# Handing sixteen expert rows from TensorE to ScalarE and GpSimd in one stage of a streaming-encoder step

## Chip, cores and metric

The kernel runs on one core of a Trainium2 chip. The metric is the device time of one execution in microseconds (us), as the median of several runs. The engines are TensorE (PE in the profile; PEld is its weight load), VectorE (DVE), ScalarE (ACT), GpSimd (POOL) and SyncE (SP). Sixteen DMA engines move data between HBM and the on-chip memory SBUF. Each engine works through its own queue in order, and the queues meet only at semaphores: a `wait_ge` holds a queue until a count is reached, a `then_inc` raises it when an instruction is done.

## What is computed

One layer over 640 tokens: five tiles of 128 (tile 0 holds the running streams, tiles 1 to 4 the new one). The first half of the layer is a gated mixer with matrix products. The second half retrieves experts, and it is where the change lies. For each token, 8 heads score 128 + 128 keys and keep 16 experts each of 16384, so each token has 128 experts. With the row u of an expert comes an activation, with its row v the output:

```python
g = jax.nn.softmax(top_s, axis=-1)
u = u_tab[eidx]
act = jax.nn.gelu(jnp.einsum("thkd,td->thk", u, xb))
coef = (g * act)
return jnp.einsum("thk,thkd->td", coef, v_tab[eidx])
```

The result is added to x, and a final RMSNorm follows.

## The kernel before

**Slots.** A tile has 128 slots (`SLOTS`), one for each expert of its tokens. For tiles 0, 3 and 4 (`SPARSE`) each slot is one gather: GpSimd issues an indirect DMA (line 614) that puts, for each of the 128 tokens, the 8 KB row `u|v` of its expert into one of six places of `ring` (`RING = 6`), 1 MB in all. The slots of the three tiles are numbered in a row; tile 3 has slots 128 to 255. Below, k counts the slots within tile 3.

**What one slot takes.** VectorE forms the dot product of u with the tile's normalised rows `h2` (`dot`, line 892; the product overwrites u). ScalarE makes the gelu (line 1181) and multiplies by the softmax weight, which gives `coef` (line 1185). Then v must be weighed by `coef`, one number per token, and added up. Two ways exist. `by_vector(s)` names the slots that VectorE weighs straight into x (`add_v`, line 912). All others go to TensorE: ScalarE makes a diagonal matrix of the coefficients (`diag`, line 1192), and TensorE multiplies it with v into the PSUM sum `accY` (`weigh`, line 1476), which the profile shows as four matmul records a slot. The sum is added to x later (`take`).

**When a place comes free.** The gather for slot k + 6 goes into the place of slot k. GpSimd therefore waits, in `freed`, for the engine that reads v last: `vadds` for VectorE's slots, `vdone` for TensorE's. GpSimd issues the gathers strictly in the order of `GATHERS`.

**The other retrieval.** Tiles 1 and 2 (`DENSE`) use no gathered v. A table `cm` of coefficients is made for half of the experts at a time, and then blocks of v are streamed and multiplied with it (line 1461). Making the table is a *filling*: for every 8 tokens VectorE writes one-hot rows (`one_hot`, lines 952 and 954), ScalarE scales them (line 1206), TensorE multiplies them (`fill`, line 1450), and ScalarE copies the product out (line 1214). VectorE may be two batches ahead of TensorE's `filled`. There are 32 such batches in a filling, and two fillings in the program.

**The order.** One list, `ORDER`, made by `weave`, sets the program order of every engine. In the first filling it alternates: a dot per slot for k = 0 to 63 of tile 3, a filling batch for about every second dot, and the pieces of eight rounds of key search for tile 4 (lines 817 to 882, mostly VectorE). All 64 of these slots go to TensorE. Behind the filling come slots 64 to 127, weighed by VectorE, with the first 64 blocks of v.

Of the kernel before, what the change touches and what calls it, by code (L numbers as in the profile page):

```python
# [8 lines left out]
ALU = mybir.AluOpType  # L9
ACT = mybir.ActivationFunctionType  # L10
# [3 lines left out]
D = 1024  # L14
# [11 lines left out]
SLOTS = HEADS * TOPK  # L26
# [17 lines left out]
X_PLACE = [0, 1, 2, 3, 0]  # L44
# [4 lines left out]
SPARSE = [0, 3, 4]  # L49
# [120 lines left out]
ORDER = weave()  # L170


def by_vector(s):


    t, k = divmod(s, SLOTS)
    if t == 0:
        return k < SLOTS // 2 and k % 2 == 1
    return k >= SLOTS // 2 or (t == 2 and k % 5 in (1, 3))


WHOLE = len(SPARSE) * SLOTS
ON_PE = [sum(not by_vector(k) for k in range(s + 1)) for s in range(WHOLE)]
ON_DVE = [s + 1 - ON_PE[s] for s in range(WHOLE)]


GATHERS = [("whole" if item[0] == "dot" else "u", item[1]) for item in ORDER if item[0] in ("dot", "udot")]


def ring_places():  # L190
    place, lay, begun, at = {}, {}, {}, 0
    for g in GATHERS:
        n = 2 if g[0] == "whole" else 1
        assert at % n == 0
        begun[at] = begun.get(at, 0) + 1
        place[g] = (at, begun[at], lay.get(at + n - 1))
        for h in range(at, at + n):
            lay[h] = g
        at = (at + n) % (2 * RING)
    return place  # L200


PLACE = ring_places()
# [83 lines left out]
def hybrid_layer(nc, x_all, cols, conv_state, lru_state, w_in, w_out, w_q, ws_t, w_a, w_i, keys_t, rows, experts,  # L287
                 y_all, v_rows, state_sample, state_prompt):
    with ExitStack() as ctx:
        def sb(name, shape, dt=F32):  # L290
            return ctx.enter_context(nc.sbuf_tensor(name, [P] + shape, dt))

        def sem(name):
            return ctx.enter_context(nc.semaphore(name))

        ring = sb("ring", [RING, 2 * D])
# [22 lines left out]
        xt = sb("xt", [4, D])  # L319
# [45 lines left out]
        coef = sb("coef", [8])  # L365
# [4 lines left out]
        left = pick[:, 512:1024].rearrange("p (h k) -> p h k", h=2)  # L370
# [59 lines left out]
        gat = [sem(f"gathered{r}") for r in range(2 * RING)]  # L430
        udots = sem("udots")
        vadds = sem("vadds")
        prep_step = sem("prep_step")
        zd_done = sem("zd_done")
        prepared = sem("prepared")
# [11 lines left out]
        coefs = sem("coefs")  # L447
# [71 lines left out]
        def freed(eng, g):  # L519

            kind, s = g
            if kind == "u":
                eng.wait_ge(udots, s + 1)
            elif by_vector(s):
                eng.wait_ge(vadds, ON_DVE[s])
            else:
                eng.wait_ge(vdone, ON_PE[s])

        def half(g):
            at = PLACE[g][0]  # L530
            return ring[:, at // 2, at % 2 * D:at % 2 * D + D]
# [42 lines left out]
        @block.gpsimd  # L574
        def _(pool):
            nc.gpsimd.memset(eps[:], EPS).then_inc(eps_set, 1)
            nc.gpsimd.memset(ident[:], 0.0).then_inc(pool_set, 1)
            pool.wait_ge(pool_set, 1)
            nc.gpsimd.affine_select(out=ident[:], in_=ident[:], compare_op=ALU.not_equal, fill=1.0, base=0,
                                    pattern=[[-1, P]], channel_multiplier=1).then_inc(pool_set, 1)  # L580
            nc.gpsimd.iota(ids[:, 0:P], [[1, P]], 0, 0).then_inc(pool_set, 1)
            nc.gpsimd.memset(ones[:], 1.0).then_inc(pool_set, 1)
            nc.gpsimd.memset(ws_s, 0.0).then_inc(pool_set, 1)
            nc.gpsimd.memset(wab[:], 0.0).then_inc(pool_set, 1)
            nc.gpsimd.memset(wib[:], 0.0).then_inc(pool_set, 1)
            nc.gpsimd.memset(last_p[:], 0.0).then_inc(pool_set, 1)
            pool.wait_ge(pool_set, 5)
            for b in range(NB):
                pool.dma_start(ws_s[b * NT:(b + 1) * NT, :, b * NT:(b + 1) * NT],
                               ws_t[0:NT, :, 0:NT]).then_inc(ws_in, 16)  # L590
            pool.dma_start(g_ffn[:], rows[0:1, 0:D].to_broadcast([P, D])).then_inc(rows_in, 16)
            pool.dma_start(keys[:], keys_t).then_inc(rows_in, 16)
            pool.dma_start(g_fin[:], rows[0:1, D:2 * D].to_broadcast([P, D])).then_inc(rows_in, 16)
            pool.dma_start(ws[:], ws_t).then_inc(wsp_in, 16)
            for spatial, loaded, count in ((ws_s, ws_in, 16 * NB), (ws[:], wsp_in, 16)):
                pool.wait_ge(loaded, count)
                nc.gpsimd.affine_select(out=spatial, in_=spatial, compare_op=ALU.is_ge, fill=0.0, base=0,
                                        pattern=[[0, GROUPS], [1, P]], channel_multiplier=-1).then_inc(pool_set, 1)

            for g in GATHERS:  # L600
                kind, s = g
                at, _, lay = PLACE[g]
                t, k = SPARSE[s // SLOTS] if kind == "whole" else DENSE[s // SLOTS], s % SLOTS
                f = FRONT_OF[t]
                per = SLOTS // ROUNDS[f]
                if k % per == 0:
                    pool.wait_ge(idx_ready, ROUND_BASE[f] + k // per + 1)
                    pool.sem_inc(pool_held, 1)
                if lay:
                    freed(pool, lay)  # L610
                    pool.sem_inc(pool_held, 1)
                index = bass.IndirectOffsetOnAxis(ap=idc[:, IDX_PLACE[t], k:k + 1], axis=0)
                if kind == "whole":
                    nc.gpsimd.indirect_dma_start(ring[:, at // 2], None, experts, index).then_inc(gat[at], 16)  # L614
                else:
                    nc.gpsimd.indirect_dma_start(half(g), None, halves, index).then_inc(gat[at], 16)  # L616

        @block.vector
        def _(v):
# [286 lines left out]
            def add_v(s):  # L906
                t = SPARSE[s // SLOTS]
                x = xt[:, X_PLACE[t]]
                v.wait_ge(coefs, s + 1)
                if ON_DVE[s] > 1:  # L910
                    v.wait_ge(vadds, ON_DVE[s] - 1)
                V.scalar_tensor_tensor(out=x, in0=ring[:, PLACE["whole", s][0] // 2, D:2 * D],  # L912
                                       scalar=coef[:, s % 8:s % 8 + 1], in1=x, op0=ALU.mult, op1=ALU.add
                                       ).then_inc(vadds, 1)
# [52 lines left out]
            def take(t):  # L967
                n = SPARSE.index(t)
                x = xt[:, X_PLACE[t]]
                v.wait_ge(vdone, ON_PE[SLOTS * (n + 1) - 1])  # L970
                v.wait_ge(vadds, ON_DVE[SLOTS * (n + 1) - 1])
                V.tensor_tensor(x, x, accY[:].rearrange("p a b -> p (a b)"), ALU.add).then_inc(y_taken, 1)
# [36 lines left out]
        def _(a):  # L1009
            A = nc.scalar  # L1010
# [167 lines left out]
            def gelu(s):  # L1178
                a.wait_ge(dots, s + 1)
                e, k = s % 8, s % SLOTS  # L1180
                A.activation(ge[:, e:e + 1], zt[:, e:e + 1], ACT.Gelu_apprx_tanh).then_inc(egelu, 1)  # L1181
                a.wait_ge(egelu, s + 1)
                if s >= 8 and by_vector(s - 8):
                    a.wait_ge(vadds, ON_DVE[s - 8])
                A.activation(coef[:, e:e + 1], ge[:, e:e + 1], ACT.Copy,  # L1185
                             scale=gc[:, IDX_PLACE[SPARSE[s // SLOTS]], k:k + 1]).then_inc(coefs, 1)
                if not by_vector(s):
                    n = ON_PE[s]
                    a.wait_ge(coefs, s + 1)
                    if n > DIAGS:  # L1190
                        a.wait_ge(vdone, n - DIAGS)
                    A.activation(diag[:, (n - 1) % DIAGS], ident[:], ACT.Copy, scale=coef[:, e:e + 1]  # L1192
                                 ).then_inc(diags, 1)
# [64 lines left out]
        def _(t):  # L1258
# [204 lines left out]
                ins.then_inc(blocks, 1)  # L1463

            def weigh(s):
                if by_vector(s):
                    return
                n, k = ON_PE[s], s % SLOTS
                first = k == 0
                final = not any(not by_vector(o) for o in range(s + 1, s - k + SLOTS))  # L1470
                if first and s:
                    t.wait_ge(y_taken, s // SLOTS)
                t.wait_ge(diags, n)
                place = PLACE["whole", s][0] // 2
                for j in range(2):
                    ins = T.matmul(accY[:, j], diag[:, (n - 1) % DIAGS], ring[:, place, D + j * 512:D + (j + 1) * 512],  # L1476
                                   start=first, stop=final)
                ins.then_inc(vdone, 1)
# [70 lines left out]
```

## Time and profile before

| what | value |
|---|---|
| median of three runs | 1841.43 us (1837.32 to 1843.55) |
| profiled execution, own time | 1844.83 us |
| span in the profile | 1842.6 us |
| PE busy | 1470.5 us, 80% |
| DVE busy | 1464.2 us, 79% |
| ACT busy | 635.5 us, 34% |
| POOL busy | 783.0 us, 42% |

The table is an average over stages with different limits. The first filling runs from 952.2 us (the first dot of tile 3) to about 1142.5 us (the last filling batch). A busy row counts the spans of instructions; on DVE neighbouring spans overlap by 0.08 us or so.

### The profile page before, as it was taken

What the parts mean: (1) busy time and instruction counts of PE and PEld (TensorE: products, weight loads), DVE (VectorE), ACT (ScalarE), POOL (GpSimd) and SP (SyncE); (2) the same over time, 40 slices, a digit from 0 to 9 for tenths busy, and PEclk for the clock granted to TensorE, in tenths of its full rate; (3) what the DMA queues carried; (4) which work ended last, traced back from release to release, by engine and by line L of the source; (5) the groups of instructions that cost most, each with busy time, mean ns of one, the idle gap of its engine ahead of it and who ended that gap; (6) DMA issues with size and microseconds to landing.
All of it is one profiled execution on the core that took longest, in us unless ns stands there. A gap on an engine that the chain in (4) does not pass through costs nothing.

```text
span 1842.6 us, 17478 instructions
## 1 busy us (share of the span) xinstructions
PE 1470.5 (80%) x4706; PEld 797.9 (43%) x4706; DVE 1464.2 (79%) x2979; ACT 635.5 (34%) x1935; POOL 783.0 (42%) x667
## 2 busy tenths in 40 slices
PE   6799796666666651976868999899998888999997
PEld 5485343433333210733745555333334555433332
DVE  1278788999998969769999989997667989766665
ACT  4335534222222221250037877221114667311111
POOL 2023233475776668748733334322222444422220
PEclk9899898887777785988979999999999888999999
DMA  9389999899999999999979989999998999999996
GB/s 353 144 325 409 373 353 375 317 376 381 399 379 394 365 409 371 392 344 366 406 277 331 344 313 350 418 417 417 417 417 335 362 351 370 400 417 417 417 417 250
DMA packets 146482, 675.78 MB, mean 367 GB/s; under 512 B 15216, under 2 KB 15472, under 8 KB 97232
## 3 DMA queue, kind: packets, MB, share of 16 engines
q0 software_dynamic: 92832, 538.39, 74.8%
q1 hardware_dynamic: 50496, 132.68, 18.7%
q10 hardware_dynamic: 3056, 3.61, 0.6%
q8 instruction: 37, 0.61, 0.1%
q14 instruction: 61, 0.50, 0.1%
HBM read 671.61 MB, written 3.01 MB: 366 GB/s over the span
## 4 chain that ended last, share of the span: by engine, by line
DMA 30%; PE 29%; DVE 21%; issue 10%; ACT 7%; POOL 2%; ACTq 0%; DVEq 0%; POOLq 0%; SPq 0%
DMA arena<-experts 20%; DMA ring<-experts,idc 10%; PE accY L1476 7%; PE pb L1461 7%; DVE ring L903 6%; PE pb L1281 4%; DVE ring L892 4%; PE pb L1290 2%; PE pb L1450 2%; ACT arena L1206 2%; PE pq L1407 2%; PE pb L1299 2%; DVE arena L952 2%; PE pb L1306 2%; POOL ring L616 1%
## 5 line engine op out<-in xcount | busy, mean ns | idle before, releaser
L614 POOL DMA_INDIRECT ring<-experts,idc x384 | 445.7, 1161 | 892.3 <-DVE xt L912 393.3
L1476 PE MATMUL accY<-ring,diag 128*128 128x512 f32 x792 | 458.9, 715 | 217.9 <-ACT diag L1192 217.6
L892 DVE CUSTOM_DVE_ANT_0 ring<-ring,h 128x1024 f32<-128x1024 f32 x384 | 466.6, 1222 | 194.3 <-DMA ring<-experts,idc 193.5
L1461 PE MATMUL pb<-arena 128*128 128x512 f32 x1024 | 473.0, 607 | 21.0 <-DMA arena<-experts 14.4
L616 POOL DMA_INDIRECT ring<-experts,idc x256 | 327.1, 1278 | 121.4 <-issue 76.0
L1181 ACT ACTIVATE ge<-zt 128x1 f32<-128x1 f32 x384 | 76.7, 200 | 790.9 <-DVE zt L892 789.3
L1476 PEld LDWEIGHTS accY<-ring,diag 128*128 128x128 f32 x792 | 160.3, 220 | 431.8 <-ACT diag L1192 294.5
L1461 PEld LDWEIGHTS pb<-arena 128*128 128x128 f32 x1024 | 186.3, 191 | 306.1 <-issue 196.4
L912 DVE SCALAR_TENSOR_TENSOR xt<-ring,coef,xt 128x1024 f32<-128x1024 f32 x186 | 238.4, 1282 | 6.5 <-ACT coef L1185 6.4
L1407 PE MATMUL pq<-arena 128*128 128x256 f32 (+1 forms) x768 | 153.2, 360 | 8.8 <-ACT arena L1176 4.7
L903 DVE CUSTOM_DVE_ANT_0 ring<-ring,arena 128x1024 f32<-128x1024 f32 x128 | 152.9, 1220 | 8.5 <-DMA ring<-experts,idc 7.9
L903 DVE CUSTOM_DVE_ANT_0 ring<-ring,h 128x1024 f32<-128x1024 f32 x128 | 151.5, 1221 | 8.1 <-DMA ring<-experts,idc 7.0
L1206 ACT ACTIVATE arena<-arena,qT 128x64 f32<-128x64 f32 x512 | 129.1, 334 | 80.5 <-DVE arena L954 80.5
L1450 PEld LDWEIGHTS pb<-arena 128*128 128x128 f32 x1024 | 131.6, 201 | 40.5 <-issue 31.6
L1407 PEld LDWEIGHTS pq<-arena 128*128 128x128 f32 x768 | 134.2, 204 | 34.4 <-issue 19.8
L1450 PE MATMUL pb<-arena 128*128 128x64 f32 x1024 | 128.1, 281 | 3.9 <-ACT arena L1206 3.9
L1185 ACT ACTIVATE coef<-ge,gc 128x1 f32<-128x1 f32 x384 | 113.3, 295 | 12.6
L952 DVE TENSOR_TENSOR arena<-iota,qT 128x1024 f32<-128x1024 f32 x64 | 78.1, 1221 | 14.7 <-PE pb L1450 14.7
L1192 ACT ACTIVATE diag<-ident,coef 128x128 f32<-128x128 f32 x198 | 79.6, 402 | 6.5
L1271 PE MATMUL pb<-ident,arena 128*128 128x128 f32 x100 | 18.9, 362 | 74.2 <-ACT arena L1044 53.5
L1281 PE MATMUL pb<-arena 128*128 128x256 f32 (+1 forms) x384 | 74.3, 357 | 3.3 <-ACT arena L1051 3.3
L1290 PE MATMUL pb<-arena 128*128 128x512 f32 x144 | 66.1, 616 | 6.3 <-ACT arena L1093 6.3
(174 smaller groups left out, 1123.8 us busy)
## 6 DMA issues: line engine op xcount, KB each, us to landing
arena<-experts SPq DMA_DIRECT2D x128, 512.0 KB, 15.1
arena<-w_q SPq DMA_DIRECT2D x12, 2048.0 KB, 19.5
arena<-w_in SPq DMA_DIRECT2D x11, 2048.0 KB, 20.7
ring<-experts,idc POOLq DMA_INDIRECT x640, 9.2
arena<-w_out SPq DMA_DIRECT2D x4, 2048.0 KB, 21.0
ring<-w_out SPq DMA_DIRECT2D x2, 2048.0 KB, 21.6
xt<-x_all SPq DMA_DIRECT2D x5, 512.0 KB, 13.5
y_all<-xt ACTq DMA_DIRECT2D x5, 512.0 KB, 3.5
```

What stands on the lines that cost most here:

```text
L614: nc.gpsimd.indirect_dma_start(ring[:, at // 2], None, experts, index).then_inc(gat[at], 16)
L616: nc.gpsimd.indirect_dma_start(half(g), None, halves, index).then_inc(gat[at], 16)
L892: V.tensor_tensor_reduce(out=half(g), in0=half(g), in1=h2[:], scale=1.0, scalar=0.0, op0=ALU.mult, op1=ALU.add, accum_out=zt[:, s % 8:s % ...
L903: V.tensor_tensor_reduce(out=half(g), in0=half(g), in1=h, scale=1.0, scalar=0.0, op0=ALU.mult, op1=ALU.add, accum_out=zd[:, u:u + 1]).then ...
L912: V.scalar_tensor_tensor(out=x, in0=ring[:, PLACE["whole", s][0] // 2, D:2 * D], scalar=coef[:, s % 8:s % 8 + 1], in1=x, op0=ALU.mult, op1 ...
L952: V.tensor_tensor(hot2[:, k % 2], iota[:].unsqueeze(1).to_broadcast([P, BATCH, P]), idT[:, 1, a].unsqueeze(2).to_broadcast([P, BATCH, P]), ...
L1206: ins = A.activation(hot1[:, k % 2, i], hot1[:, k % 2, i], ACT.Copy, scale=idT[:, 2, n * BATCH + i:n * BATCH + i + 1])
L1281: ins = T.matmul(pflat[:, o:o + w], wt[:, c, m * P:(m + 1) * P], hT[:, c, 0:w], start=c == 0, stop=c == DC - 1)
L1407: ins = T.matmul(pq[:, q * w:(q + 1) * w], wt[:, c, o:o + P], h2T[:, c, 0:w], start=c == 0, stop=c == DC - 1)
L1450: ins = T.matmul(pb[:, k % 4, i * BLOCKS:(i + 1) * BLOCKS], hot2[:, k % 2, i], hot1[:, k % 2, i], start=True, stop=True)
L1461: ins = T.matmul(pb[:, 2 * j + k], cm[:, i, j * P:(j + 1) * P], vring[:, n % VRING, k * 512:(k + 1) * 512], start=i == 0, stop=i == BLOCKS ...
L1476: ins = T.matmul(accY[:, j], diag[:, (n - 1) % DIAGS], ring[:, place, D + j * 512:D + (j + 1) * 512], start=first, stop=final)
```

## The change

In the first filling, the sixteen slots with k = 1, 5, 9, ..., 61 leave TensorE (`by_pool`). For them ScalarE makes no diagonal. It multiplies the gathered v by `coef` in place (an activation over 128x1024), and GpSimd then adds the weighed row to x (a `tensor_tensor` over 128x1024). The place in the ring comes free when that add is done (`padds`). GpSimd's queue is now `POOL_ORDER`: the adds stand among the gathers, each behind the third gather that follows the slot's own `mix` entry in `ORDER`. VectorE's first add into the same x (slot 64) waits for all sixteen. The second filling keeps its division.

```diff
+def by_pool(s):
+    t, k = divmod(s, SLOTS)
+    return t == 1 and k < SLOTS // 2 and k % 4 == 1
+def by_pe(s):
+    return not by_vector(s) and not by_pool(s)
...
+def pool_order():
+    made, held = [], []
+    for item in ORDER:
+        if item[0] in ("dot", "udot"):
+            made.append(("whole" if item[0] == "dot" else "u", item[1]))
+            held = [(left - 1, add) for left, add in held]
+            while held and held[0][0] <= 0:
+                made.append(held.pop(0)[1])
+        if item[0] == "mix" and by_pool(item[1]):
+            held.append((3, ("add", item[1])))
+    return made + [add for _, add in held]
...
             elif by_vector(s):
                 eng.wait_ge(vadds, ON_DVE[s])
+            elif by_pool(s):
+                eng.wait_ge(padds, ON_POOL[s])
             else:
                 eng.wait_ge(vdone, ON_PE[s])
...
+            def add_weighed(s):
+                x = xt[:, X_PLACE[SPARSE[s // SLOTS]]]
+                pool.wait_ge(weighed, ON_POOL[s])
+                if ON_POOL[s] > 1:
+                    pool.wait_ge(padds, ON_POOL[s] - 1)
+                nc.gpsimd.tensor_tensor(x, x, ring[:, PLACE["whole", s][0] // 2, D:2 * D], ALU.add).then_inc(padds, 1)
...
                 v.wait_ge(coefs, s + 1)
+                if s == 3 * SLOTS // 2:
+                    v.wait_ge(padds, ON_POOL[s])
...
-                if not by_vector(s):
+                if by_pool(s):
+                    v_row = ring[:, PLACE["whole", s][0] // 2, D:2 * D]
+                    a.wait_ge(coefs, s + 1)
+                    A.activation(v_row, v_row, ACT.Copy, scale=coef[:, e:e + 1]).then_inc(weighed, 1)
+                if by_pe(s):
                     n = ON_PE[s]
...
             def weigh(s):
-                if by_vector(s):
+                if not by_pe(s):
                     return
```

On GpSimd, from the first gathers of tile 3 on, the program before held only gathers (`udots` frees places of the tiles before, `vdone` those of TensorE's slots):

```order
L614 DMA ring<-experts,idc 128x2048 [waits idx_ready,udots]
L614 DMA ring<-experts,idc 128x2048 [waits udots] x5
L614 DMA ring<-experts,idc 128x2048 [waits vdone] x10
L614 DMA ring<-experts,idc 128x2048 [waits idx_ready,vdone]
L614 DMA ring<-experts,idc 128x2048 [waits vdone] x15
```

In the same place of the changed program GpSimd's queue reads as follows (line 646 is the gather, 655 the add):

```order
L646 DMA ring<-experts,idc 128x2048 [waits idx_ready,udots]
L646 DMA ring<-experts,idc 128x2048 [waits udots] x5
L655 TENSOR_TENSOR xt<-xt,ring 128x1024 [waits weighed]
L646 DMA ring<-experts,idc 128x2048 [waits vdone]
L646 DMA ring<-experts,idc 128x2048 [waits padds]
L646 DMA ring<-experts,idc 128x2048 [waits vdone] x2
L655 TENSOR_TENSOR xt<-xt,ring 128x1024 [waits padds,weighed]
```

The add of slot 1 stands between the gathers of slots 5 and 6, that of slot 5 between those of slots 9 and 10, and so on: the gather of slot k + 5, which waits for TensorE's slot k - 1 alone, now stands behind the add of slot k.

On ScalarE, slots 0 and 1 of the stage and the first filling batch stood like this before:

```order
L1181 ACTIVATE ge<-zt 128x1 [waits dots]
L1185 ACTIVATE coef<-ge,gc 128x1 [waits egelu]
L1192 ACTIVATE diag<-ident,coef 128x128 [waits vdone,coefs]
L1206 ACTIVATE arena<-arena,qT 128x64 [waits hot_done]
L1206 ACTIVATE arena<-arena,qT 128x64 x7
```

The same place after the change, for slot 1 and the batch behind it:

```order
L1228 ACTIVATE ge<-zt 128x1 [waits dots]
L1232 ACTIVATE coef<-ge,gc 128x1 [waits egelu]
L1237 ACTIVATE ring<-ring,coef 128x1024 [waits coefs]
L1257 ACTIVATE arena<-arena,qT 128x64 [waits hot_done]
L1257 ACTIVATE arena<-arena,qT 128x64 x7
```

The weighing stands where the diagonal stood, ahead of the batch's scaling. VectorE's order is the same in both programs, and TensorE's lacks the sixteen slots' matmuls.

## Rows read from the trace of the kernel before

**Rows 1.** Busy us (instructions) by engine: the first filling; slots 64 to 127 behind it.

```profile
core 0: us, PE busy (x) PEld busy (x) DVE busy (x) ACT busy (x) POOL busy (x), PEclk, DMA share, GB/s
952.20:1142.50 190.30, 172.49 (x760) 107.40 (x760) 177.60 (x400) 140.49 (x490) 74.59 (x59) 0.95 0.87 316
1142.50:1400.00 257.50, 244.82 (x566) 99.74 (x566) 202.30 (x372) 51.94 (x172) 71.00 (x69) 0.99 1.02 417
```

**Rows 2.** Groups in 952.2:1142.5: line, operation, tiles, count | busy, mean ns | idle before, releaser.

```profile
L1476 PE MATMUL accY<-ring,diag 128*128 128x512 f32 x240 | 118.3, 627 | 19.2 <-ACT diag L1192 19.2
L614 POOL DMA_INDIRECT ring<-experts,idc x59 | 74.6, 1264 | 120.4 <-PE accY L1476 113.7 <-issue 6.8
L892 DVE CUSTOM_DVE_ANT_0 ring<-ring,h 128x1024 f32<-128x1024 f32 x61 | 73.0, 1219 | 3.7 <-DMA ring<-experts,idc 3.6
...
L952 DVE TENSOR_TENSOR arena<-iota,qT 128x1024 f32<-128x1024 f32 x32 | 39.0, 1220 | 8.3 <-PE pb L1450 8.3
L1192 ACT ACTIVATE diag<-ident,coef 128x128 f32<-128x128 f32 x61 | 24.5, 402 | 2.0
L954 DVE TENSOR_TENSOR arena<-iota,qT 128x512 f32<-128x512 f32 x32 | 21.9, 685 | 0.0
...
L851 DVE TENSOR_TENSOR pick<-selu,iota 128x1024 f32<-128x1024 uint32 x4 | 4.9, 1224 | 0.1
```

**Rows 3.** Waits in 952.2:1142.5: who waited for whom, us in total, times, longest.

```profile
POOL ring L614 <- PE accY L1476: 113.7, 47, 12.2
...
DVE arena L952 <- PE pb L1450: 8.3, 4, 3.1
...
DVE ring L892 <- DMA ring<-experts,idc: 3.6, 4, 1.9
```

**Rows 4.** The chain of waits within the filling: start us, us, what.

```profile
1019.24 3.49 PE accY L1476 x8
1022.73 1.73 PE pb L1450 x16
1024.46 1.79 PE accY L1476 x4
...
1027.04 10.05 DMA ring<-experts,idc
...
1038.35 1.14 DVE arena L952
1039.49 0.60 DVE arena L954
```

**Rows 5.** Timeline of GpSimd: start us, us, instruction [idle before, releaser].

```profile
961.80 1.68 POOL L614 DMA_INDIRECT ring<-experts,idc  x1 [1.70 <-PE accY L1476]
963.79 1.43 POOL L614 DMA_INDIRECT ring<-experts,idc  x1 [0.30 <-issue]
967.02 0.94 POOL L614 DMA_INDIRECT ring<-experts,idc  x1 [1.80 <-PE accY L1476]
969.03 1.56 POOL L614 DMA_INDIRECT ring<-experts,idc  x1 [1.07 <-PE accY L1476]
```

**Rows 6.** Timeline of VectorE in the same stretch.

```profile
961.45 1.22 DVE L952 TENSOR_TENSOR arena<-iota,qT 128x1024 f32<-128x1024 f32 x1
...
963.19 1.22 DVE L892 CUSTOM_DVE_ANT_0 ring<-ring,h 128x1024 f32<-128x1024 f32 x1
...
966.60 0.42 DVE L820 FIND_INDEX8 sel<-best,pick 128x8 uint32<-128x256 f32 x1
...
968.56 1.22 DVE L952 TENSOR_TENSOR arena<-iota,qT 128x1024 f32<-128x1024 f32 x1
```

**Rows 7.** Line 1044, another place of the program: an activation with per-token scale over 128x1024.

```profile
L1044 ACT ACTIVATE arena<-xt,rs x5: 1134/1148/1149, 12.9 to 731.5; 128x1024 f32<-128x1024 f32 x5
```

**Rows 8.** GpSimd's groups, whole span: its elementwise work, all at the start.

```profile
L597 POOL TENSOR_SCALAR_AFFINE_SELECT ws<-ws 128x512 f32<-128x512 f32 x1 | 0.6, 637 | 5.7 <-DMA ws<-ws_t 5.7
...
L579 POOL TENSOR_SCALAR_AFFINE_SELECT ident<-ident 128x128 f32<-128x128 f32 x1 | 0.3, 291 | 0.2 <-POOL ident L577 0.2
```

More of the change, by code:

```diff
@@ L179, in by_vector @@
     return k >= SLOTS // 2 or (t == 2 and k % 5 in (1, 3))
+def by_pool(s):
[3 more added lines that the diff above has]
+    return not by_vector(s) and not by_pool(s)
 WHOLE = len(SPARSE) * SLOTS
-ON_PE = [sum(not by_vector(k) for k in range(s + 1)) for s in range(WHOLE)]
-ON_DVE = [s + 1 - ON_PE[s] for s in range(WHOLE)]
+ON_PE = [sum(by_pe(k) for k in range(s + 1)) for s in range(WHOLE)]
+ON_DVE = [sum(by_vector(k) for k in range(s + 1)) for s in range(WHOLE)]
+ON_POOL = [sum(by_pool(k) for k in range(s + 1)) for s in range(WHOLE)]
 GATHERS = [("whole" if item[0] == "dot" else "u", item[1]) for item in ORDER if item[0] in ("dot", "udot")]
+def pool_order():
[9 more added lines that the diff above has]
+    return made + [add for _, add in held]
+POOL_ORDER = pool_order()
 def ring_places():
@@ L432, in hybrid_layer @@
         vadds = sem("vadds")
+        weighed = sem("weighed")
+        padds = sem("padds")
         prep_step = sem("prep_step")
@@ L598, in _, with gather @@
                                         pattern=[[0, GROUPS], [1, P]], channel_multiplier=-1).then_inc(pool_set, 1)
-            for g in GATHERS:
+            def gather(g):
                 kind, s = g
@@ L616, in _ @@
                     nc.gpsimd.indirect_dma_start(half(g), None, halves, index).then_inc(gat[at], 16)
+            def add_weighed(s):
[4 more added lines that the diff above has]
+                nc.gpsimd.tensor_tensor(x, x, ring[:, PLACE["whole", s][0] // 2, D:2 * D], ALU.add).then_inc(padds, 1)
+            for item in POOL_ORDER:
+                if item[0] == "add":
+                    add_weighed(item[1])
+                else:
+                    gather(item)
         @block.vector
@@ L1469, in weigh @@
                 first = k == 0
-                final = not any(not by_vector(o) for o in range(s + 1, s - k + SLOTS))
+                final = not any(by_pe(o) for o in range(s + 1, s - k + SLOTS))
                 if first and s:
```

## The prediction

> **What bounds the kernel now.** I read the busy time by stretch first, because the change touches one stretch only. In the first filling, 190.3 us long, VectorE is busy for 177.6 us and TensorE for 172.5 us, while the DMA engines are at 0.87 [rows 1]. So two engines are nearly full, VectorE more so: it is idle for 190.3 - 177.6 = 12.7 us. Behind the filling the DMA share is 1.02 at 417 GB/s [rows 1]: that stretch is as long as its transfers, whatever the engines do, and it can't begin its stream before the filling is over. So what the filling gains or loses goes to the end one for one.
>
> Next, what VectorE's 12.7 us of idle time are: 8.3 us before a batch's one-hot rows, where TensorE was late with an earlier batch, and 3.6 us for gathers that had not landed [rows 3]. The second kind comes from TensorE too. GpSimd waited 113.7 us for TensorE to free places of the ring [rows 3], and the chain shows how it ends: TensorE works off a backlog (3.49 us for two slots, 1.73 us for a batch, 1.79 us for a slot), only then is the gather issued, and VectorE gets it 10 us later [rows 4]. So nearly all of VectorE's idle time has its root in TensorE's queue, and that is what the change can win. **The most it can win is about 12.7 us**, 0.7% of the time, since 177.6 us of VectorE's work stay as they are.
>
> **The change, part by part.**
>
> *TensorE* loses 16 slots at 3.49 / 2 = 1.74 us each [rows 4]: 27.9 us of 172.5. It is then no longer close to the bound.
>
> *ScalarE* makes 16 diagonals less at 0.40 us [rows 2] and 16 weighings more. Line 1044 is the same kind of activation over the same shape: 1.15 us [rows 7]. That is 16 x (1.15 - 0.40) = 12.0 us on top of 140.5 [rows 1], so it is busy for 152 of 190 us. It hides beside VectorE, unless it falls just ahead of a batch's scaling, which waits behind the weighing in ScalarE's queue: 0.75 us then, and VectorE may be two batches ahead, so I cost it at nothing; without that cover it is at most those 12 us.
>
> *GpSimd* gets 16 adds. No row of the trace has an add on GpSimd. The nearest is the affine select, one tile read and one written: 291 ns for 128 elements per partition and 637 ns for 512 [rows 8], so 0.90 ns for each further element and 1.10 us for 1024. An add reads two tiles. If the second is read beside the first it takes 1.1 us; if they are read one after the other it takes 1024 x 0.90 = 0.92 us more, 2.0 us. I take 2.0 us, since the select's slope is already near one element per ns, with only one tile to read. The Trainium skill (GPSIMD Engine Reference, Performance versus the Vector engine) says that both operands share one read port and gives 4497 ns for 2048 elements; half of that, an estimate of 2.25 us, would raise the loss below from 22.4 to 25.2 us. GpSimd has the time: it is busy for 74.6 of 190.3 us [rows 1].
>
> *What the adds do to VectorE* is the term that decides. The trace shows that the two engines get in each other's way. A gather is 0.94 us long when it begins beside a search that reads one tile (967.02, behind the search of 966.60). It takes 1.68, 1.43 and 1.56 us when it begins during an instruction that reads two tiles from SBUF: the one-hot product from 961.45 to 962.67, the dot from 963.19 to 964.41, the product from 968.56 to 969.78 [rows 5, 6]. Each of the three gathers ends 0.81 us after that instruction ends (963.48, 965.22, 970.59). So GpSimd stood still until VectorE's instruction was over and then went on. The mean of 1264 ns against 0.94 says that this is common in the filling [rows 2]. A gather needs only its list of indices from SBUF, and VectorE's next instruction isn't visibly put back by that. An add reads two full tiles, for its whole length. Whether VectorE's next two-tile instruction then stands still for the length of the add, no row of before shows: the bounds are 0 and 16 x 2.0 = 32 us. I take it that the exclusion works both ways, since the trace shows it whole-instruction-wise in one direction.
>
> The Trainium skill (SBUF — State Buffer, Who interferes with whom) has this as a rule against the change: a VectorE instruction with two SBUF inputs and a GpSimd instruction that reads SBUF exclude each other, and whichever begins first keeps the other out for its whole length. The rows show the half of it in which GpSimd waits, to 0.01 us; with the other half the sum is the one below, without it the first rival.
>
> How much of the adds' time falls on such instructions: dots and one-hot products follow each other at 1.14 us, the short product takes 0.60 us [rows 4]; the dot's span of 1.22 us is the same as the product's [rows 2]. 61 x 1.14 + 32 x 1.14 + 32 x 0.60 = 125 us, and the wide products of the key search (four like line 851, as many with the indices, some short ones) add about 10: 135 of 190 us, 0.7 of the time. In the other 0.3 VectorE searches one tile or is idle, and an add costs it nothing. The loss is 16 x 2.0 x 0.7 = **22.4 us**.
>
> *GpSimd's queue.* The add of slot k waits for ScalarE's weighing, and behind it stand the gather of slot k + 5 and all later ones. That gather used to need only slot k - 1 to be free. Now it also waits for the dot of slot k, some 1.7 us of ScalarE, and the add. On the other hand TensorE's backlog of up to 10 us, which delayed the same gathers, is gone. I count these two against each other, and say so in a rival.
>
> *The rest*: VectorE's wait for `padds` at slot 64 comes after the last add was runnable for several dots (at most one add, 2 us, once); the diagonals' ring and the sums' first and last matmuls only change their counts. Nothing.
>
> **Sum.** VectorE's work 177.6 + standing still 22.4 = 200.0 us. Of the 12.7 us of idle time I leave half, 6 us: TensorE's backlog goes, but ScalarE is fuller, and GpSimd's adds put some gathers back. The filling then takes 206.0 instead of 190.3 us: +15.7 us. On the profiled execution's 1844.83 us that is 1860.5, a ratio of 1.0085; on the median of 1841.43 us, which is 0.2% shorter than the profiled execution, **1857 us**.
>
> **Rivals.**
>
> 1. *The exclusion works one way only*: GpSimd waits for VectorE, but VectorE never stands still for GpSimd. Then the change does what it can: VectorE's 177.6 us and some 5 us of idle time, 182.6, so -7.7 us: **1834 us**. For it: no VectorE instruction behind a held gather begins late [rows 5, 6]. Against it: a gather reads so little that it couldn't show. It decides if dots keep following each other at 1.14 us beside an add.
> 2. *The add is short*, both tiles read side by side: 16 x 1.1 x 0.7 = 12.3 us; 177.6 + 12.3 + 6 = 195.9, +5.6 us: **1847 us**. For it: the select's price per element [rows 8]. Against it: the second operand.
> 3. *The queue comes on top*: each add puts the gather of slot k + 5 back so far that VectorE waits for it, beside standing still. VectorE's waits for gathers were about 0.9 us each, 1.9 at most [rows 3]; 16 x 0.9 = 14.4 us more: **1872 us**. For it: six places, a landing time of 10 us [rows 4] and about 3 us a slot (190.3 / 64) leave a ring round of 18 us with little to spare. Against it: with VectorE slower the round gets longer too, about 19 us.
>
> That the change doesn't do what it says can be left out: the order shows the sixteen adds and the missing matmuls.
>
> **How the numbers follow.** Forecast 0.58, rival 1 0.15, rival 2 0.15, rival 3 0.12. The range: 1836 to 1874 us leaves out most of rival 1 (0.13) and the far end of rival 3 (0.06); within it lie the forecast with an add between 1.1 us and the length of a contested 2.5 us. About 0.3% (5.5 us) is what a measurement of this kernel can tell from no change. Faster by more than that: rival 1, 0.15 with a short add's lucky end. Within: half of rival 2 and the low end of the forecast, 0.15. Slower: the rest, 0.70.
>
> **What would show it.** In the changed profile GpSimd has 16 adds of about 2 us, and beside them dots or one-hot products of VectorE that are longer than 1.22 us, or begin late with no releaser named. VectorE's busy or unexplained time in the filling is then some 22 us more, TensorE's busy time 28 us less, and the filling ends near 1158 us. If the dots keep their 1.14 us, rival 1 holds. If VectorE's idle time names gathers instead, rival 3 holds. I would be wrong altogether if the stretch behind the filling didn't pass the loss on, which would show as a DMA share below 1 before and above it later, or if TensorE's granted clock, 0.95 in the filling [rows 1], fell so far in its new gaps that TensorE became the bound again.

## The result

The changed kernel takes 1864.53 us (median of four runs, 1861.79 to 1869.87), the kernel before 1842.49 us in the runs beside it. The ratio is 1.0139, 95% interval 1.0108 to 1.0171: **1.4% slower**, some 22 us on the medians. The forecast was 1857 us, slower, with a range of 1836 to 1874 us.

The profiled execution of the changed kernel has a span of 1863.2 us, 20.6 us more than before. Where that lies, by the busy time by stretch (start:end and length in us, then busy us and instructions of each engine, granted clock, DMA share, GB/s). The filling is cut here at the end of its last one-hot product, which in the kernel before is 1141.2 us instead of the 1142.5 of [rows 1]. The row for before in this cut:

```profile
952.20:1141.20 189.00, 171.19 (x751) 106.47 (x752) 176.30 (x391) 139.20 (x484) 73.80 (x59) 0.95 0.87 316
```

The changed kernel, the filling and the stretch behind it:

```profile
core 0: us, PE busy (x) PEld busy (x) DVE busy (x) ACT busy (x) POOL busy (x), PEclk, DMA share, GB/s
949.50:1163.70 214.20, 165.08 (x694) 104.13 (x695) 201.43 (x391) 150.53 (x485) 118.82 (x73) 0.86 0.75 276
...
1163.70:1421.00 257.30, 245.86 (x572) 99.51 (x571) 200.38 (x378) 48.48 (x167) 74.65 (x71) 1.00 1.01 414
```

The filling is 25.2 us longer (214.2 against 189.0). VectorE carries out the same 391 instructions and is busy for 25.1 us more (201.43 against 176.30). Its idle time is the same: 12.8 us against 12.7. TensorE is less busy, at a lower granted clock (0.86 against 0.95). The stretch behind has a DMA share of 1.01, as before (1.02), so it is still as long as its transfers.

Which of VectorE's instructions grew, by the groups of the filling (line, operation, tiles, count, busy us, mean ns, idle before and its releaser):

```profile
L1527 PE MATMUL accY<-ring,diag 128*128 128x512 f32 x180 | 105.7, 720 | 50.3 <-ACT diag L1243 50.3
L937 DVE CUSTOM_DVE_ANT_0 ring<-ring,h 128x1024 f32<-128x1024 f32 x61 | 79.4, 1324 | 1.8 <-DMA ring<-experts,idc 1.7
L646 POOL DMA_INDIRECT ring<-experts,idc x58 | 77.7, 1340 | 72.5 <-PE accY L1527 59.9 <-issue 10.3 <-POOL xt L655 1.2
...
L999 DVE TENSOR_TENSOR arena<-iota,qT 128x1024 f32<-128x1024 f32 x32 | 50.7, 1585 | 10.3 <-PE pb L1501 10.3
L655 POOL TENSOR_TENSOR xt<-xt,ring 128x1024 f32<-128x1024 f32 x15 | 41.9, 2791 | 28.2 <-ACT ring L1237 28.1
...
L1001 DVE TENSOR_TENSOR arena<-iota,qT 128x512 f32<-128x512 f32 x32 | 23.9, 747 | 0.0
...
L880 DVE TENSOR_TENSOR pick<-vals 128x256 f32<-128x256 f32 x8 | 8.0, 1036 | 0.0
```

The dots (line 937) grew from 73.0 to 79.4 us, the one-hot products (999) from 39.0 to 50.7, the short ones (1001) from 21.9 to 23.9 [rows 2]. All read two tiles from SBUF. Line 880, the sums of the key search, reads two tiles as well and grew from 3.0 to 8.0 us. In the kernel before it is line 835:

```profile
L835 DVE TENSOR_TENSOR pick<-vals 128x256 f32<-128x256 f32 x8 | 3.0, 420 | 0.0
```

The four together are 6.4 + 11.7 + 2.0 + 5.0 = 25.1 us, all of VectorE's growth. Fifteen of the sixteen adds lie in the filling; the last begins at 1169.12, behind it, and makes nothing longer.

One place in the timeline shows it as it happens (start us, us, instruction, idle before):

```profile
966.80 1.23 DVE L896 TENSOR_TENSOR pick<-selu,iota 128x1024 f32<-128x1024 uint32 x1
...
967.25 2.98 POOL L655 TENSOR_TENSOR xt<-xt,ring 128x1024 f32<-128x1024 f32 x1 [1.50 <-ACT ring L1237]
967.95 3.37 DVE L999 TENSOR_TENSOR arena<-iota,qT 128x1024 f32<-128x1024 f32 x1
...
971.23 0.68 DVE L1001 TENSOR_TENSOR arena<-iota,qT 128x512 f32<-128x512 f32 x1
```

GpSimd's add comes up at 967.25, in the middle of VectorE's two-tile instruction that ends at 968.03. It is over at 970.23, 2.20 us after that end. VectorE's next product should take 1.22 us and takes 3.37: it ends at 971.32, 1.09 us after the add. So the add waited for the one instruction, and the next one waited for the add. An add that nothing holds takes 2.35 us. Beside every one of the fifteen adds some two-tile instruction of VectorE is longer than usual: by 2.1 to 2.2 us in eight places, by 0.5 to 1.3 us in six, where it comes up later in the add, and by 2.8 us in one, which no run explains.

### The profile page after: what moved, and what is told of

Read it like the earlier page. It is cut to its first block, busy times and chain, and to the rows that moved or that the text cites. A ratio compares the mean times of both kernels' runs of the same rounds, so it can differ in the third digit from the quotient of the medians.

```text
span 1863.2 us, 17365 instructions
## 1 busy us (share of the span) xinstructions
PE 1461.2 (78%) x4642; PEld 791.6 (42%) x4642; DVE 1488.8 (80%) x2979; ACT 647.3 (35%) x1935; POOL 835.2 (45%) x683
## 4 chain that ended last, share of the span: by engine, by line
DMA 28%; DVE 26%; PE 23%; issue 13%; ACT 7%; POOL 3%; ACTq 0%; DVEq 0%; POOLq 0%
DMA ring<-experts,idc 18%; DMA arena<-experts 9%; DVE ring L948 7%; PE accY L1527 6%; DVE ring L937 4%; PE pb L1512 4%; PE pb L1332 4%; PE pb L1341 2%; DVE xt L959 2%; DVE arena L999 2%; ACT arena L1257 2%; PE pq L1458 2%; PE pb L1350 2%; PE pb L1357 1%; DVE arena L1001 1%
## 5 line engine op out<-in xcount | busy, mean ns | idle before, releaser
L646 POOL DMA_INDIRECT ring<-experts,idc x384 | 445.8, 1161 | 839.1 <-DVE xt L959 399.0
L1527 PE MATMUL accY<-ring,diag 128*128 128x512 f32 x728 | 446.0, 748 | 247.6 <-ACT diag L1243 245.6
L1512 PE MATMUL pb<-arena 128*128 128x512 f32 x1024 | 472.9, 606 | 18.6 <-DMA arena<-experts 11.5
L648 POOL DMA_INDIRECT ring<-experts,idc x256 | 335.0, 1309 | 112.3 <-issue 79.5
L1527 PEld LDWEIGHTS accY<-ring,diag 128*128 128x128 f32 x728 | 151.7, 228 | 453.3 <-ACT diag L1243 323.0
L1512 PEld LDWEIGHTS pb<-arena 128*128 128x128 f32 x1024 | 185.2, 190 | 304.6 <-issue 190.0
L1501 PEld LDWEIGHTS pb<-arena 128*128 128x128 f32 x1024 | 133.7, 204 | 46.9 <-issue 31.6
L999 DVE TENSOR_TENSOR arena<-iota,qT 128x1024 f32<-128x1024 f32 x64 | 89.7, 1402 | 19.2 <-PE pb L1501 19.2
L1243 ACT ACTIVATE diag<-ident,coef 128x128 f32<-128x128 f32 x182 | 73.1, 402 | 5.9
L1332 PEld LDWEIGHTS pb<-arena 128*128 128x128 f32 x384 | 65.8, 200 | 12.2 <-ACT arena L1098 4.4
## 6 DMA issues: line engine op xcount, KB each, us to landing
arena<-w_in SPq DMA_DIRECT2D x11, 2048.0 KB, 21.9
```

Of the source, the lines that this page charges most:

```text
L999: V.tensor_tensor(hot2[:, k % 2], iota[:].unsqueeze(1).to_broadcast([P, BATCH, P]), idT[:, 1, a].unsqueeze(2).to_broadcast([P, BATCH, P]), ...
L1332: ins = T.matmul(pflat[:, o:o + w], wt[:, c, m * P:(m + 1) * P], hT[:, c, 0:w], start=c == 0, stop=c == DC - 1)
L1501: ins = T.matmul(pb[:, k % 4, i * BLOCKS:(i + 1) * BLOCKS], hot2[:, k % 2, i], hot1[:, k % 2, i], start=True, stop=True)
L1512: ins = T.matmul(pb[:, 2 * j + k], cm[:, i, j * P:(j + 1) * P], vring[:, n % VRING, k * 512:(k + 1) * 512], start=i == 0, stop=i == BLOCKS ...
```

## The experiments

All ratios are against runs of the kernel before on the same chip, with their 95% interval; "filling" is the profiled length, cut as above. The table gathers what the experiments gave, each from the profile's busy time by stretch. The three right-hand columns come from one profiled execution each, and the three kernels without GpSimd's adds in which TensorE keeps all its slots have fillings of 189.0, 183.9 and 188.0 us at times that the runs can't tell apart, so a difference of some us between two fillings shows nothing by itself:

| kernel | ratio | filling us | VectorE busy | VectorE idle |
|---|---|---|---|---|
| before | 1 | 189.0 | 176.3 | 12.7 |
| changed | 1.0139 [1.0108, 1.0171] | 214.2 | 201.4 | 12.8 |
| GpSimd only writes | 0.9985 [0.9963, 1.0008] | 196.8 | 176.8 | 20.0 |
| half the add | 1.0038 [1.0019, 1.0057] | 198.5 | 183.8 | 14.7 |
| one tile read | 1.0053 [1.0028, 1.0077] | 197.2 | 181.9 | 15.3 |
| counting row in PSUM, with adds | 1.0081 [1.0055, 1.0106] | 200.4 | 188.3 | 12.1 |
| add one gather later | 1.0097 [1.0074, 1.0120] | 212.6 | 200.7 | 11.9 |
| no weighing, no add | 0.9978 [0.9954, 1.0001] | 188.5 | 176.0 | 12.5 |
| weighing, no add | 0.9993 [0.9973, 1.0014] | 190.2 | 176.1 | 14.1 |
| VectorE weighs the sixteen | 1.0067 [1.0037, 1.0098] | 206.2 | 194.5 | 11.7 |
| before, counting row in PSUM | 0.9985 [0.9962, 1.0008] | 183.9 | 176.0 | 7.9 |
| the same, key search too | 0.9998 [0.9977, 1.0019] | 188.0 | 176.4 | 11.6 |

**GpSimd writes instead of adding.** Does VectorE stand still because GpSimd reads, or do late gathers make the loss?

```diff
-                x = xt[:, X_PLACE[SPARSE[s // SLOTS]]]
...
-                nc.gpsimd.tensor_tensor(x, x, ring[:, PLACE["whole", s][0] // 2, D:2 * D], ALU.add).then_inc(padds, 1)
+                nc.gpsimd.memset(ring[:, PLACE["whole", s][0] // 2, :], 0.0).then_inc(padds, 1)
```

> The sixteen adds are replaced by GpSimd writing zeros over the slot's whole place in the ring (128x2048, no tile read), so the sixteen weighed rows are left out of x. Waits, queue and ScalarE's weighing stay as in the changed kernel. Theory (VectorE stands still because GpSimd's add reads SBUF): VectorE keeps its 1.14 us per dot, the filling takes some 189 us or less and the time is 1834 to 1845 us. Rival (GpSimd's queue: gathers behind the adds come late): the queue is as it was, so the time stays near that of the changed kernel, 1858 to 1866 us.

Measured: 0.9985, no difference from before that the runs can tell; the 1841.34 us are in the theory's range, but the filling, 196.8 us, is longer than the 189 us it expected. VectorE's 25 us are gone (176.8 us busy). GpSimd's writes are 1.81 us long and VectorE doesn't notice them. The timeline of GpSimd, then that of VectorE:

```profile
964.24 1.82 POOL L654 MEMSET ring<- 128x2048 f32 x1
```

```profile
964.48 0.68 DVE L1000 TENSOR_TENSOR arena<-iota,qT 128x512 f32<-128x512 f32 x1
965.08 1.22 DVE L936 CUSTOM_DVE_ANT_0 ring<-ring,h 128x1024 f32<-128x1024 f32 x1
```

The short product and the dot run through the write at their usual lengths, and the longest of the program's 64 wide one-hot products is 1.23 us, as before. The queue with its waits is the one of the changed kernel, so the rival that lays the loss on the queue falls. VectorE's idle time is 20.0 us in this profile, 7.3 us more than before, but the runs' time doesn't show it.

**Half the add.**

```diff
-                nc.gpsimd.tensor_tensor(x, x, ring[:, PLACE["whole", s][0] // 2, D:2 * D], ALU.add).then_inc(padds, 1)
+                a = slice(0, D // 2)
+                nc.gpsimd.tensor_tensor(x[:, a], x[:, a], ring[:, PLACE["whole", s][0] // 2, D:D + D // 2], ALU.add
+                                        ).then_inc(padds, 1)
```

> The adds cover 512 of the 1024 columns; the other half of the sixteen weighed rows is left out of x. Theory: VectorE's standing still goes with the length of the add, 25 us become about 13, and the time is about 1852 us (1848 to 1857). Rival (queue): what waits on what is the same, the time stays within 4 us of the changed kernel's 1864 us.

Measured: 1.0038, 1849.85 us, in the theory's range, but standing still went from 25.1 to 7.5 us, not to the 13 us expected. The groups of GpSimd over the whole span:

```profile
L656 POOL TENSOR_TENSOR xt<-xt,ring 128x512 f32<-128x512 f32 x16 | 26.0, 1625 | 27.0 <-ACT ring L1239 26.9
```

The shortest of these adds takes 1.27 us, against 2.35 us for the full width. A full hold is 1.07 us here (a product of 2.29 instead of 1.22 us), half of the 2.15 us before. But only ten of the fifteen adds in the filling hold anything, for 7.5 us together. During the other five VectorE searches one tile, or waits for a gather or a batch, until the add is all but over. So the loss falls faster than the length.

**One tile read.** GpSimd multiplies in place instead of adding.

```diff
-                x = xt[:, X_PLACE[SPARSE[s // SLOTS]]]
...
-                nc.gpsimd.tensor_tensor(x, x, ring[:, PLACE["whole", s][0] // 2, D:2 * D], ALU.add).then_inc(padds, 1)
+                v_row = ring[:, PLACE["whole", s][0] // 2, D:2 * D]
+                nc.gpsimd.tensor_scalar(v_row, v_row, 1.0, None, ALU.mult).then_inc(padds, 1)
```

> GpSimd multiplies the weighed row by 1.0 in place instead of adding it to x: one tile read in place of two, and the sixteen rows are left out of x. Theory (VectorE is held as long as GpSimd reads): an instruction of 1.1 to 1.3 us, some 12 us of standing still, 1848 to 1856 us. Rival (only an instruction that reads two tiles holds VectorE): as without adds, 1837 to 1845 us.

Measured: 1.0053, 1848.53 us, in the expected range by other terms than expected. The instruction is not 1.1 to 1.3 but 2.8 to 3.8 us long, longer than the add, and yet VectorE is busy for 5.6 us more only. GpSimd's timeline in two places, then VectorE's:

```profile
963.50 3.59 POOL L655 TENSOR_SCALAR ring<-ring 128x1024 f32<-128x1024 f32 x1 [0.33 <-ACT ring L1237]
...
1059.38 2.80 POOL L655 TENSOR_SCALAR ring<-ring 128x1024 f32<-128x1024 f32 x1
```

```profile
963.23 1.23 DVE L896 TENSOR_TENSOR pick<-selu,iota 128x1024 f32<-128x1024 uint32 x1
964.38 2.06 DVE L999 TENSOR_TENSOR arena<-iota,qT 128x1024 f32<-128x1024 f32 x1
966.35 0.68 DVE L1001 TENSOR_TENSOR arena<-iota,qT 128x512 f32<-128x512 f32 x1
...
1060.60 1.22 DVE L937 CUSTOM_DVE_ANT_0 ring<-ring,h 128x1024 f32<-128x1024 f32 x1
```

VectorE's product is 2.06 - 1.22 = 0.84 us late and over at 966.44, while GpSimd's instruction still lasts until 967.09; the short product behind it reads two tiles as well and takes its usual 0.68 us beside it. At 1060.60 a whole dot takes its usual 1.22 us between the start and the end of GpSimd's instruction. None of the fifteen in the filling holds VectorE for more than 0.85 us, and nine hold nothing. So VectorE is not held for GpSimd's whole instruction here but for a first part of it, 0.84 us for one tile of 1024 columns against 2.15 us for the add's two. That one engine keeps the other out for its whole length, as the prediction states the rule, does not hold for this instruction. That this part is the one in which GpSimd reads is my inference; the profile doesn't show its reads.

**One operand of VectorE in PSUM.** The counting row of the one-hot products is copied into a PSUM bank that is free by then, so that they read one tile from SBUF and one from PSUM.

```diff
+                V.tensor_copy(pq[:, 0:P], iota[:]).then_inc(prep_step, 1)
...
-                V.tensor_tensor(hot2[:, k % 2], iota[:].unsqueeze(1).to_broadcast([P, BATCH, P]),
+                V.tensor_tensor(hot2[:, k % 2], pq[:, 0:P].unsqueeze(1).to_broadcast([P, BATCH, P]),
...
```

> The changed kernel, with the counting row that the one-hot products read copied into PSUM once, so that these products have one input in SBUF and one in PSUM. Theory (an instruction is held only if both its inputs lie in SBUF): no one-hot product is longer than 1.23 us any more; about 14 of the 25 us fell on those products, part of that passes to the next dot, and the time is 1848 to 1858 us. Rival (GpSimd's add holds any VectorE instruction): no change, 1860 to 1868 us, with one-hot products of 3.4 us.

Measured: 1.0081, 1854.64 us, as the theory expected. The longest of the program's 64 wide one-hot products is 1.23 us, against 3.37 us in the changed kernel. GpSimd's timeline, then VectorE's:

```profile
1017.51 2.52 POOL L655 TENSOR_TENSOR xt<-xt,ring 128x1024 f32<-128x1024 f32 x1
...
1031.96 2.35 POOL L655 TENSOR_TENSOR xt<-xt,ring 128x1024 f32<-128x1024 f32 x1 [2.27 <-ACT ring L1240]
```

```profile
1018.97 1.22 DVE L1002 TENSOR_TENSOR arena<-pq,qT 128x1024 f32<-128x1024 f32 x1 [1.15 <-PE pb L1504]
...
1031.99 3.41 DVE L937 CUSTOM_DVE_ANT_0 ring<-ring,h 128x1024 f32<-128x1024 f32 x1 [0.23 <-DMA ring<-experts,idc]
```

The one-hot product begins in the midst of an add (1017.51 to 1020.03) and takes its usual 1.22 us. The dot, which still reads two SBUF tiles, comes up beside an add and takes 3.41 us. Standing still fell from 25.1 to 12 us. The exclusion is therefore between instructions that read two SBUF tiles and GpSimd's reading, not between the engines as such. The Trainium skill (SBUF — State Buffer, Who interferes with whom) says both: an instruction of VectorE with at most one SBUF input, outside its two-port modes, doesn't contend with GpSimd, and one with two doesn't contend with an instruction of GpSimd that only writes. These two runs agree: 1.22 us beside an add and 1.22 us beside a write.

**The control.** The kernel before, without adds, gets the same edit.

```diff
+                V.tensor_copy(pq[:, 0:P], iota[:]).then_inc(prep_step, 1)
...
-                V.tensor_tensor(hot1[:, k % 2], iota[:, h * BLOCKS:(h + 1) * BLOCKS].unsqueeze(1).to_broadcast(
+                V.tensor_tensor(hot1[:, k % 2], pq[:, h * BLOCKS:(h + 1) * BLOCKS].unsqueeze(1).to_broadcast(
...
```

> The kernel before, with the counting row in PSUM: the control for the run with adds. No adds, so nothing to be held: within 5 us of the kernel before. GpSimd's gathers that begin beside a one-hot product should take 0.94 us instead of up to 2 us, if that is the same exclusion.

Measured: 0.9985, no difference that the runs can tell and within the 5 us expected. In the profile GpSimd's gathers in the filling went from a mean of 1264 ns [rows 2] to 1079. The fourteen that begin during a wide one-hot product all take 0.94 us; in the kernel before the fourteen such gathers took 0.97 to 3.12 us. So they are no longer held. A version with the key search's counting row in PSUM as well was meant to beat both kernels (`counted` is filled once the copy is made):

```diff
-                    [P, 4 * TOPK, TOPK]), iota[:, 0:TOPK].unsqueeze(1).to_broadcast([P, 4 * TOPK, TOPK]), ALU.is_equal))
+                    [P, 4 * TOPK, TOPK]), (pq if counted else iota)[:, 0:TOPK].unsqueeze(1).to_broadcast([P, 4 * TOPK, TOPK]), ALU.is_equal))
```

> A version meant to beat both: the kernel before, with the counting row in PSUM for the one-hot products and for tile 4's key search, and no adds on GpSimd. If gathers that are no longer held start in time, the two fillings take 5 and 3 us less and the time is 0.2 to 0.6% below that of before. If the earlier 0.15% was scatter, it is within 0.1% of before.

Measured: 0.9998, no difference (1025 ns a gather): it doesn't beat the kernel before. Shorter gathers alone bring nothing that can be measured.

**The adds' place.** Adds behind the fourth instead of the third gather, so that the gather of slot k + 5 no longer stands behind the add of slot k.

```diff
-            held.append((3, ("add", item[1])))
+            held.append((4, ("add", item[1])))
```

> The adds stand four gathers behind their place instead of three, so that the gather of slot k + 5 stands ahead of the add of slot k again and only that of k + 6 waits for it. Theory (VectorE held by the adds): as many adds beside as many dots, within 4 us of the changed kernel, 1860 to 1868 us. Rival (queue): sixteen gathers are issued 2 to 4 us sooner, and the time falls by 5 us or more, below 1859 us.

Measured: 1863.69 us, within 1 us of the changed kernel's median, as the theory expected; the ratio, 1.0097, is lower than 1.0139, against other runs of the kernel before, and the intervals overlap. VectorE stands still for 24.4 us. The place costs little while the adds hold VectorE.

**TensorE's relief alone.** The sixteen slots get their coefficient and nothing else.

```diff
             elif by_pool(s):
-                eng.wait_ge(padds, ON_POOL[s])
+                eng.wait_ge(coefs, s + 1)
...
-                if item[0] == "add":
-                    add_weighed(item[1])
-                else:
+                if item[0] != "add":
                     gather(item)
...
-                if by_pool(s):
-                    v_row = ring[:, PLACE["whole", s][0] // 2, D:2 * D]
-                    a.wait_ge(coefs, s + 1)
-                    A.activation(v_row, v_row, ACT.Copy, scale=coef[:, e:e + 1]).then_inc(weighed, 1)
```

> TensorE's relief alone: the sixteen slots get their coefficient and nothing else (no weighing, no add), their places come free with the coefficient, and their share is left out of the output. If VectorE's 12.7 us of idle time in the filling come from TensorE's backlog, half of it goes and the time is about 1835 us (1831 to 1838). Rival (the idle time is a chain from ScalarE through TensorE that is as long with fewer slots): no gain, 1839 to 1845 us, with four waits of VectorE for a batch as before.

Measured: 0.9978 [0.9954, 1.0001], 1840.18 us. That is in the rival's range, though the interval leaves room for a gain of up to 8.5 us. The filling is as long as before: 188.5 us, VectorE idle for 12.5. TensorE has a quarter of the weighings less and VectorE waits for it as long as ever. The waits in the filling (who for whom, us, times, longest):

```profile
PE accY L1519 <- ACT diag L1235: 34.5, 14, 5.3
...
DVE arena L995 <- PE pb L1493: 9.4, 5, 3.1
```

TensorE's waiting for ScalarE's diagonals went up, from 19.2 us [rows 2] to 34.5 us, and its busy time went down from 171.2 to 155.4 us: what it saved it spends waiting. Its mean granted clock in the filling is 0.89, against 0.95 before.

**ScalarE's weighing without the adds** separates the weighing from GpSimd's queue.

```diff
             elif by_pool(s):
-                eng.wait_ge(padds, ON_POOL[s])
+                eng.wait_ge(weighed, ON_POOL[s])
...
-                if item[0] == "add":
-                    add_weighed(item[1])
-                else:
+                if item[0] != "add":
                     gather(item)
...
```

> The changed kernel without GpSimd's adds: ScalarE weighs the sixteen rows, their places come free with that, and nothing adds them, so their share is left out of x. With the run that left out both, it prices ScalarE's weighing; with the write-only run, it prices GpSimd's queue. If VectorE's idle time grows because batches wait behind ScalarE's weighings, the filling is some 197 us as in the write-only run and the time about 1841 us. If GpSimd's queue makes it, the filling is about 188 us as without both, and the time about 1836 us.

Measured: 0.9993, 1840.3 us, the filling 190.2 us, nearer to the 188 us expected if GpSimd's queue makes the idle time. The filling is 1.7 us longer than with no weighing and 6.6 us shorter than with the writes. In the latter VectorE's waits for gathers are 7.1 us against 4.6 here, those for batches 12.1 against 8.8. Whether the weighings and the queue cost that much, single profiles can't show; at the end of the program none of the three kernels can be told from before.

**VectorE does it itself.** The kernel before, with the sixteen slots among VectorE's.

```diff
-    return k >= SLOTS // 2 or (t == 2 and k % 5 in (1, 3))
+    return k >= SLOTS // 2 or (t == 2 and k % 5 in (1, 3)) or (t == 1 and k % 4 == 1)
```

> The kernel before, with the same sixteen slots weighed and added by VectorE itself, in their places in its order. VectorE's own instruction is 1.2 us long, 16 x 1.2 = 19 us, against 25 us of standing still beside GpSimd. If VectorE's time is what counts, the time is 1856 to 1862 us, a little below that of the changed kernel; if the order of the queues matters more, it is above 1864 us or below 1850 us.

Measured: 1.0067, 1853.76 us, between the expected ranges and in none of them. The ratio is half of the changed kernel's and the intervals don't meet (that of the run with the adds one gather later does touch it). In the filling, which holds fifteen of the sixteen here too, VectorE is busy for 18.2 us more than before (194.5 against 176.3), less than the 25.1 us that it loses by standing still beside GpSimd's adds.

## Why the prediction was right, and where it wasn't

- **Mutual exclusion: right, and shown.** The step from one direction (GpSimd's gathers wait for VectorE's two-tile instructions [rows 5, 6]) to the other was an assumption. The write-only run, the run with an operand in PSUM and the timeline of the changed kernel show it, and rival 1 falls. Only "for its whole length" goes too far: the add holds VectorE for 2.15 of its 2.35 us, the one-tile instruction for 0.85 of 2.8 to 3.8 us at the most.
- **The loss: 22.4 us forecast, 25.1 us measured.** The add is 2.35 us long where it is free, and 2.15 us of it hold VectorE, not 2.0. Fifteen adds, not sixteen, fall in the filling and hold VectorE for 1.7 us each on average, nearly 0.8 of a full hold where the sum has 0.7. The share came out near, but not by the sum's reason, that in 0.3 of the time an add costs nothing: all fifteen cost something, because an add that begins beside a search still holds the two-tile instruction behind it (the shortest holds are 0.5 us). The estimate from the Trainium skill (GPSIMD Engine Reference, Performance versus the Vector engine: half of 4497 ns, 2.25 us) was nearer to the 2.35 us than my sum from the affine select. Rival 2, a short add, falls.
- **The idle time: the step that failed.** I laid VectorE's 12.7 us on TensorE's backlog and took half of it off. It stayed 12.8 us, and it stayed 12.5 us with TensorE's sixteen slots gone altogether. TensorE's busy time fell by 6.1 us (165.1 against 171.2), not by the 28 us forecast. The waits of the changed filling suggest what the idle time is:

```profile
PE accY L1527 <- ACT diag L1243: 50.3, 25, 7.4
ACT arena L1257 <- DVE arena L1001: 36.7, 21, 3.6
...
DVE arena L999 <- PE pb L1501: 10.3, 4, 3.2
DVE ring L937 <- DMA ring<-experts,idc: 1.7, 2, 1.0
```

VectorE waits for TensorE's batch, TensorE for ScalarE's diagonal, and ScalarE, which works in order, for VectorE's one-hot rows. The chain closes on VectorE. I read its links as latencies, not as a queue that gets shorter when TensorE has less to do. The changed kernel's chain at one of the four long waits:

```profile
976.32 0.41 ACT diag L1243
...
976.77 3.78 PE accY L1527 x4
980.55 1.82 PE pb L1501 x16
982.37 0.95 PE psc L1479 x8
983.32 3.44 PE accY L1527 x8
986.75 1.75 PE pb L1501 x16
```

Behind 7.4 us without work, waiting for the diagonal, TensorE's first slot takes 3.78 us where a slot usually takes 1.74 [rows 4], as at the lower of its two clock levels (1.2 against 2.4 GHz); the mean granted clock is 0.83 from 970 to 990 us. So the relief also costs clock: 0.86 over the filling against 0.95, and 0.89 in the run with the relief alone. A matmul record of the weighing takes 720 ns on average, 627 before [rows 2]. TensorE didn't become the bound by it, since VectorE is busy for 201 of 214 us. In these profiles **next to none of the 12.7 us that the prediction called the most the change can win was had by relieving TensorE.** No run separates the round trip from the lower clock.
- **One for one to the end: nearly.** The first block of v begins at 1158.2 us before and at 1177.4 us after:

```profile
L1461 PE MATMUL pb<-arena x1024: 592/592/1191, 1158.2 to 1829.8; 128*128 128x512 f32 x171
```

```profile
L1512 PE MATMUL pb<-arena x1024: 592/592/1057, 1177.4 to 1850.4; 128*128 128x512 f32 x171
```

From the filling's start to the first block of v the changed kernel loses 21.9 us, not 25.2: between the last one-hot product and the first block there are 13.7 us instead of 17.0. The loads of v come sooner there, relative to the filling's end: just before the first block TensorE waits 1.7 us for them, 5.1 us before. Behind that the two kernels run alike, 244.5 and 244.6 us for the first 64 blocks. So of the sum, 22.4 - 6.7 = 15.7 us, the measured terms are 25.1 + 0.1 - 3.3 = 21.9 us. The filling begins 2.7 us earlier than before and the end comes 1.4 us later behind the first block, which gives the 20.6 us of the spans. That the forecast lies within 8 us of the measured time is in part luck: the 3.3 us that didn't reach the end cover part of the idle time that didn't go.
- **The queue** (rival 3): it doesn't come on top. VectorE waits for gathers for 1.7 us with the adds and for 7.1 us with writes in the same queue, against 3.6 us before [rows 3]. My reading, not shown by a run of its own, is that the time in which VectorE stands still is time in which the gathers land.

What stays open: why the relieved kernel gains nothing even at the second link, ScalarE, and what it would gain at the clock of before. No run took ScalarE's work away from behind VectorE's.

## What to carry to other kernels

Idle engine time is not free to use when two engines keep each other out, as GpSimd and VectorE do here: the adds on an engine busy for 40% of the stretch cost VectorE more than doing them itself did. A profile can show one direction of such an exclusion before the change is tried, if one asks whether an instruction that should have a fixed length is longer beside certain others, and ends at a fixed distance from their ends. And an engine that is 91% busy may still be no bottleneck: here a run with the work simply left out showed that its partner's idle time didn't go with it.

## What was not expected of the hardware

- A one-input instruction of GpSimd over 128x1024 (multiplication by a constant, in place) took 2.8 us at the least, more than the two-input add's 2.35 us, and held VectorE for 0.85 us at the most; a two-tile dot ran in its usual 1.22 us beside it.
- A gather that GpSimd issues waits for VectorE's two-tile instructions as an add does, but was not seen to hold them: beside the gathers of the kernel before, no wide one-hot product is longer than 1.23 us. Taking these products out of its way shortened it from 1264 to 1079 ns on average and gave no measurable time.
- TensorE's granted clock in the filling was 0.83 to 0.90 in all nine runs in which it has sixteen slots less, and 0.95 to 0.97 in the three in which it has them all.
